# A hybrid retention and S5 decoder layer on eight cores: order of the S5 work in pass 1, a weight load in two blocks, Toeplitz loads and decode operands issued elsewhere

## The chip, the cores and the metric

One Trainium2 chip, all eight cores. Each core runs the same program on its own data. The metric is the device time in microseconds (us) of the slowest core for one execution; lower is better.

## The reference, cut to what matters

One layer of an inference step. Each core gets one prompt of 2048 tokens and 16 decode sequences of 8 tokens, which makes 17 tiles of 128 tokens (16 of the prompt and one of decode).

```python
h = rms_norm(x, norm1_g) * (1 + sc1) + sh1
q, k, v, g, u, gate_r, gate_s = jnp.split(h @ w_in, IN_SPLITS, axis=-1)
# retention: per chunk of 128 tokens
scores = jnp.einsum('bnihd,bnjhd->bnhij', qc, kc) * decay
out = scores @ v + (q @ r_prev) * q_in        # r_prev: state carried over chunks
ret = rms_normalize(out) * silu(g)
# S5: diagonal complex state space model, 32 groups of 16 channels and 64 states
bu = einsum('blgm,gpm->blgp', u, b_bar); h_l = lam_bar * h_(l-1) + bu_l
ssm = gelu(einsum('blgp,gmp->blgm', h, c).real + d * u)
ssm = ssm * sigmoid(ssm @ w_glu)
merged = sigmoid(gate_r) * (ret @ w_br) + sigmoid(gate_s) * (ssm @ w_bs)
x = x + gt1 * (merged @ w_out)
h2 = rms_norm(x, norm2_g) * (1 + sc2) + sh2
x = x + gt2 * (square(relu(h2 @ w_up)) @ w_down)
```

Outputs are the normalized rows of every tile, the retention states and the S5 states of the prompt and of the 16 decode sequences. The decode sequences start from given states.

## The kernel before

The program is written out by hand, an instruction stream for each engine with semaphores between them: `pe_program` (TensorE, in the profile PE), `act_program` (ScalarE, ACT), `dve_program` (VectorE, DVE), `pool_program` (GpSimd, POOL, which also issues the weight loads) and `sp_program` (SyncE, SP, which only issues DMAs). Each engine runs its stream in order, so the text of the program is the schedule. A name such as `ret_1` exists in several of these programs: each engine has its own share of the step.

**Start** (to about 100 us): modulation vectors, S5 tables, first tiles. **Pass 1** (`for T in range(3, NT)`, NT = 17; about 100 to 340 us) makes for each tile T the projections, the retention and half of the gates. PE runs in iteration T, in this order: `front_1(T+1)` (L703), `qk_1` (L729), `qkT_1(T-1)`, `vg_1` (L748), `scores_1(T-1)` (L807), `retT_1(T-2)` (L800), `u_1` (L760), `gate_1(T, 0)` (L774), `ret_1(T-1)` (L826 to L835; for the decode tile PD = 8 it is L842 and L846), the S5 products if there are any, `gate_1(T, 1)` (L774). DVE turns the scores into masked scores `Pm_1(T-1)` (L1876), which `ret_1(T-1)` needs. **Pass 2** (to about 570 us) makes branches, merge and output projection; **the feed-forward** (to the end) runs in groups of four tiles.

The S5 runs in eight sub-units s, two for every four prompt tiles. `S_IT = [7, 9, 12, 14, 16, 18, 20, 22]` gives the iteration in which each begins: `state_S5(s)` on PE (L914, products of the inputs into the states), a copy `Dsb_S5` on ACT (L1427), rotations on DVE and POOL. Two iterations later it ends: `state_S5(s)` on DVE (L1971, L1978, L1983) writes the operand `Sprev`, `out_S5(s)` on PE (L926, L931) makes the outputs in banks 2 and 3, and `gelu_S5(s)` on ACT (L1434) takes them out. So iterations 9, 14 and 16 both begin one and end another, iteration 11 only ends one, and 7 and 12 only begin one. PE's `out_S5` first waits for ACT's `ts_1(T, 0)` (L1397), which frees bank 2. In iteration 9 PE also has `ret_dec` (L853), which waits for ACT's copy of the decode retention (L1532).

SP's queue in iteration 6 (L2692 and after) is `load_x(10)` (L2549), `load_rot(8)` (L2554), `store_gt(2)` (L2641), `load_U8(0)` (L2598, the inputs that `state_S5(0)` reads in iteration 7) and `load_toep` (eight DMAs, L2628, the operands of the Toeplitz matrix). Both `load_U8(0)` and `load_toep` wait for `t_pool`, that is for the last S5 table that POOL makes (L2306). ACT's `toep_1(0)` reads the eighth Toeplitz load at the end of iteration 7.

POOL loads `wGr`, the 1024 columns of `w_in` for the first gate, with one DMA in iteration 13 (`cast_load`, L597), `wbr` in 14 and `wbs` in 16. The first reader of `wGr` is `gate_r(0)` (L1058), with which pass 2 begins.

In the feed-forward, the new retention state of decode sequence b is made in three steps: DVE's `Vm_F(b)` (L2211) masks v, PE's `state_dec(b)` (L1281) multiplies, DVE's `Rn_F(b)` (L2220) adds the old state. `state_dec(3)` waits for `Vm_F(3)`, and behind it on PE stands `down_F` of tile 3 (L1239). `end_F(T)` (L2232 and after) is DVE's work on a finished tile.

## Time and profile before

| | us |
|---|---|
| median of 3 executions (lowest, highest) | 1058.33 (1057.41, 1062.42) |
| the profiled execution | 1061.97 |
| its span, from first to last instruction, slowest core (5) | 1060.1 |
| spans of the eight cores | 1044.1 to 1060.1 |
| PE busy on core 5 | 974.1 (92%) |

A row of a timeline gives the start in us from the start of the span, the time taken, engine, line, operation and count; in brackets stands the idle time of the engine just before it and what ended it. "issue" means that the engine waited for nothing that the profile shows. Unless a group says otherwise, its rows are of core 5. The slowest core sets the metric, and which of cores 1, 2, 5 and 6 it is differs by a few us.

### The profile page before, as it was taken

How to read it: one execution, taken by the hardware profiler on the slowest of the kernel's cores; microseconds unless marked ns; L12 is line 12 of the kernel's file. 1: busy time of each engine (PE TensorE's matmuls, PEld its weight loads, DVE VectorE, ACT ScalarE, POOL GpSimd, SP SyncE). 2: the span in 40 equal slices, each digit the busy share in tenths (PEclk: the TensorE clock that was granted, in tenths of full speed). 3: DMA queues.
4: the chain of work that ended last, by engine and by line, in shares of the span. 5: the costliest groups of instructions: out<-in, count | busy, mean ns of one | idle time of the engine just before them, and what ended most of it. 6: DMA issues, size and time to landing. Idle time of an engine off the chain costs nothing.

```text
span 1060.1 us, 25795 instructions; the slowest of 8 cores (1044.1 to 1060.1 us)
## 1 busy us (share of the span) xinstructions
PE 974.1 (92%) x9348; PEld 607.4 (57%) x9348; DVE 528.9 (50%) x1022; ACT 399.7 (38%) x877; POOL 291.4 (27%) x276
## 2 busy tenths in 40 slices
PE   0278999999999899999999999999999999999997
PEld 0135767676767787777885444444444444444465
DVE  4774546866787488965654221332233223321332
ACT  1317776856665225544354520033102310232011
POOL 1766884544354135423334100000000000000000
PEclk9999999989999899999999999999999999999999
DMA  9998989779595987859899992510234014301331
GB/s 164 180 171 201 170 171 172 196 118 191 120 214 103 192 167 171 247 153 248 198 249 188 216 193 78 159 55 1 79 100 119 1 61 139 100 1 30 85 95 41
DMA packets 124347, 146.73 MB, mean 138 GB/s; under 512 B 53560, under 2 KB 83000, under 8 KB 124224
## 3 DMA queue, kind: packets, MB, share of 16 engines
q1 hardware_dynamic: 86592, 89.11, 29.8%
q0 software_dynamic: 30720, 45.62, 29.5%
q10 hardware_dynamic: 6912, 10.36, 2.8%
q8 instruction: 78, 1.28, 0.5%
q14 instruction: 45, 0.37, 0.1%
HBM read 148.46 MB, written 42.21 MB: 180 GB/s over the span
## 4 chain that ended last, share of the span: by engine, by line
PE 79%; DMA 12%; DVE 3%; issue 3%; ACT 2%; POOL 1%; SPq 0%; ACTq 0%; DVEq 0%; POOLq 0%
PE PS L1222 19%; PE PS L1239 17%; PE PS L729 5%; PE PS L748 5%; PE PS L774 5%; PE PS L1058 4%; PE PS L1102 4%; DMA arena<-w_in 4%; PE PS L1268 2%; PE PS L760 2%; PE PS L1144 2%; PE PS L1121 2%; DMA arena<-cols 1%; PE PS L1227 1%; ACT arena L1331 1%
## 5 line engine op out<-in xcount | busy, mean ns | idle before, releaser
L1222 PE MATMUL PS<-arena 128*128 128x512 bf16 x1024 | 222.2, 379 | 0.5 <-DVE arena L2101 0.5
L1239 PE MATMUL PS<-arena 128*128 128x512 bf16 x896 | 197.4, 381 | 0.0
L1222 PEld LDWEIGHTS PS<-arena 128*128 128x128 bf16 x1024 | 100.1, 98 | 120.8 <-issue 0.7
L1239 PEld LDWEIGHTS PS<-arena 128*128 128x128 bf16 x896 | 87.5, 98 | 103.6 <-issue 2.2
L2530 POOL TENSOR_TENSOR arena<-arena 128x1 f32<-128x1 f32 x17 | 9.6, 563 | 457.8 <-DVE arena L2239 432.2
L1630 ACT ACTIVATE arena<-PS 128x512 bf16<-128x512 f32 x136 | 80.1, 597 | 138.9 <-PE PS L1222 122.8
L2203 DVE TENSOR_TENSOR arena<-arena 128x512 bf16<-128x512 bf16 x136 | 57.2, 424 | 145.0 <-ACT arena L1630 144.7
L1331 ACT ACTIVATE arena<-PS,arena 128x128 bf16<-128x128 bf16 x256 | 92.9, 472 | 48.2 <-PE PS L703 28.3
L1636 ACT ACTIVATE arena<-arena 128x1024 bf16<-128x1024 f32 x16 | 16.9, 1056 | 224.0 <-DVE arena L2235 224.0
L2232 DVE TENSOR_TENSOR arena<-PS,arena 128x1024 f32<-128x1024 f32 x16 | 19.6, 1225 | 124.5 <-PE PS L1239 94.5
L729 PE MATMUL PS<-arena 128*128 128x512 bf16 x272 | 63.0, 386 | 9.7 <-DMA arena<-w_in 8.1
L1058 PE MATMUL PS<-arena 128*128 128x128 bf16 x1088 | 64.2, 219 | 7.3 <-issue 5.7
L2483 POOL TENSOR_TENSOR arena<-arena 128x1024 f32<-128x1024 f32 x17 | 44.5, 2615 | 85.5 <-DVE arena L2101 79.2
L1058 PEld LDWEIGHTS PS<-arena 128*128 128x128 bf16 x1088 | 61.4, 98 | 8.4 <-issue 8.3
L748 PE MATMUL PS<-arena 128*128 128x512 bf16 x272 | 61.6, 379 | 0.0
L1102 PE MATMUL PS<-arena 128*128 128x512 bf16 x272 | 61.3, 379 | 0.1
L2306 POOL TENSOR_TENSOR arena<-arena 128x16 f32<-128x16 f32 (+7 forms) x66 | 55.3, 838 | 8.5 <-POOL arena L2306 0.2
L774 PE MATMUL PS<-arena 128*128 128x128 bf16 x896 | 56.2, 222 | 1.4 <-issue 1.4
L703 PE MATMUL PS<-arena 128*128 128x128 bf16 x272 | 21.5, 224 | 38.6 <-DVE arena L1838 38.4
L774 PEld LDWEIGHTS PS<-arena 128*128 128x128 bf16 x896 | 52.5, 100 | 1.8 <-issue 1.5
L729 PEld LDWEIGHTS PS<-arena 128*128 128x128 bf16 x272 | 26.1, 99 | 39.4 <-issue 12.2
L748 PEld LDWEIGHTS PS<-arena 128*128 128x128 bf16 x272 | 25.7, 98 | 30.9 <-issue 2.1
(204 smaller groups left out, 1462.9 us busy)
## 6 DMA issues: line engine op xcount, KB each, us to landing
arena<-xin SPq DMA_DIRECT2D x34, 512.0 KB, 9.5
x1d<-arena SPq DMA_DIRECT2D x17, 512.0 KB, 7.8
arena<-x1d SPq DMA_DIRECT2D x17, 512.0 KB, 5.9
arena<-w_in POOLq DMA_DIRECT2D x4, 2048.0 KB, 39.8
arena<-w_ada POOLq DMA_DIRECT2D x8, 1024.0 KB, 14.7
arena<-w_up POOLq DMA_DIRECT2D x8, 1024.0 KB, 17.8
arena<-w_down POOLq DMA_DIRECT2D x4, 2048.0 KB, 54.4
yout<-arena SPq DMA_DIRECT2D x16, 512.0 KB, 3.5
```

Of the source, the lines that this page charges most:

```text
L729: ins = e.matmul(bank(j), lhsT=hT[:, k, :], rhs=wQK[:, k, j * 512:(j + 1) * 512], start=k == 0, stop=k == 7)
L748: ins = e.matmul(bank(2 + j), lhsT=hT[:, k, :], rhs=wVG[:, k, j * 512:(j + 1) * 512], start=k == 0, stop=k == 7)
L774: ins = e.matmul(bank(b)[:, mi * 128:(mi + 1) * 128], lhsT=wGs[:, k, m * 128:(m + 1) * 128], rhs=hT[:, k, :], start=k == 0, stop=k == 7)
L1058: ins = e.matmul(bank(hh)[:, mi * 128:(mi + 1) * 128], lhsT=wGr[:, k, m * 128:(m + 1) * 128], rhs=hT[:, k, :], start=k == 0, stop=k == 7)
L1102: ins = e.matmul(bank(out_bank(T) + hf), lhsT=mrg2[T % 2][:, k, :], rhs=wout[:, k, hf * 512:(hf + 1) * 512], start=k == 0, stop=k == 7)
L1222: ins = e.matmul(bank(2 + i % 4), lhsT=wup[pos // 4][:, k, pos % 4 * 128:(pos % 4 + 1) * 128], rhs=hTq[:, :, k, :], start=k == 0, stop=k == 7)
L1239: ins = e.matmul(bank(b + hf), lhsT=hid_of(g, j, f), rhs=wdn(f)[:, hf * 512:(hf + 1) * 512], start=n == 0 and f % 8 == 0, stop=n == 3 and ...
L1331: ins = e.activation(out=dst[:, k, :], in_=bankbf(b)[:, k * 128:(k + 1) * 128], func=AF.Identity, scale=scale_[:, k, 0:1], bias=shift_[:, ...
L1630: e.activation(out=rl2[i % 2], in_=bank(2 + i % 4), func=AF.Relu).then_inc(f_rl, 1)
L2203: e.tensor_tensor(out=hidc[pos], in0=rl2[i % 2], in1=rl2[i % 2], op=MUL).then_inc(f_hid, 1)
L2306: done(e.tensor_tensor(out=o, in0=a, in1=b, op=op))
L2483: e.tensor_tensor(out=x2[n % 2], in0=battn, in1=x2[n % 2], op=ADD).then_inc(p_x1, 1)
```

## The change

On PE, in an iteration that begins a sub-unit, `state_S5` now stands in front of `ret_1`; in one that ends a sub-unit, `out_S5` stands behind `gate_1(T, 1)`. ACT's `Dsb_S5` and `gelu_S5` are moved to match. On DVE, `state_S5` stands behind `Pm_1` and `gs_1`. The load of `wGr` is split into rows 0 to 511 in iteration 13 and rows 512 to 1023 in iteration 15. `load_toep` is the first thing that SP does in iteration 6. In the feed-forward, DVE runs `Rn_F(2)` and `Vm_F(3)` before `end_F(1)`.

```diff
 # pe_program, pass 1
                 gate_1(T, 0)
-                ret_1(T - 1)
-                if T in WST_IT:
-                    tables_wst(WST_IT.index(T))
                 if s_begun(T) is not None:
                     for j in range(2):
                         e.wait_ge(r_rt, 2 * T + 1 + j)
                     state_S5(s_begun(T), 0)
-                if s_ended(T) is not None:
-                    e.wait_ge(p_ts, n_g1(T) + 1)
-                    e.wait_ge(r_gs, T + 1)
-                    out_S5(s_ended(T), 2)
+                ret_1(T - 1)
+                if T in WST_IT:
+                    tables_wst(WST_IT.index(T))
...
                 gate_1(T, 1)
+                if s_ended(T) is not None:
+                    e.wait_ge(p_ts, n_g1(T) + 1)
+                    e.wait_ge(r_gs, T + 1)
+                    out_S5(s_ended(T), 2)
 # gate_r, down_pair
-                e.wait_ge(d_wG, 32)
+                e.wait_ge(d_wG, 48)
...
-                    e.wait_ge(d_wdn[c], 32 if c < 3 else 48)
+                    e.wait_ge(d_wdn[c], 32 if c < 3 else 64)
 # act_program, pass 1
+                if s_begun(T) is not None:
+                    Dsb_S5(s_begun(T), 0)
                 if T >= 1 and T - 1 != PD:
                     squares_1(T - 1)
...
-                if s_begun(T) is not None:
-                    Dsb_S5(s_begun(T), 0)
-                if s_ended(T) is not None:
-                    gelu_S5(s_ended(T), 2)
...
                     ts_1(T, 1)
                     store_ts(T)
+                if s_ended(T) is not None:
+                    gelu_S5(s_ended(T), 2)
 # dve_program, pass 1
                 rot_1(T)
-                if s_ended(T) is not None:
-                    state_S5(s_ended(T))
...
                 gs_1(T)
+                if s_ended(T) is not None:
+                    state_S5(s_ended(T))
 # dve_program, feed-forward
-                        if T != 1:
+                        if T not in (1, 2):
                             Rn_F(T)
                             if T % 4 < 3:
                                 Vm_F(T + 1)
-                        if T == 0:
-                            Rn_F(1)
-                            Vm_F(2)
+                        if T < 2:
+                            Rn_F(T + 1)
+                            Vm_F(T + 2)
                         end_F(T)
 # pool_program
                 if T == 13:
                     e.wait_ge(m_mmB, 8)
-                    cast_load(e, wGr, w_in, d_wG, 2560, 3584)
+                    cast_load(e, wGr[:, 0:4, :], w_in[0:512, :], d_wG, 2560, 3584)
+                if T == 15:
+                    cast_load(e, wGr[:, 4:8, :], w_in[512:1024, :], d_wG, 2560, 3584)
 # sp_program
+                if T == 6:
+                    load_toep()
                 if T + 4 < NT:
                     load_x(T + 4)
...
-                if T == 6:
-                    load_toep()
```

The engine streams differ at three places that matter. The first is PE's stream in iteration 9, from the end of `gate_1(9, 0)` to `front_1(11)` (L914 is `state_S5`, L842 and L846 are the decode tile's `ret_1`, L853 is `ret_dec`, L774 `gate_1`, L926 and L931 `out_S5`):

```order
+L914 MATMUL PS<-arena 64x64 [waits r_rt,d_U81]
+L914 MATMUL PS<-arena 64x64 x31
 L842 MATMUL PS<-arena 128x128 [waits r_Pm,r_vb,r_retf,d_R0b]
 L846 MATMUL PS<-arena 128x8 x16
```

```order
-L914 MATMUL PS<-arena 64x64 [waits r_rt,d_U81]
-L914 MATMUL PS<-arena 64x64 x31
+L853 MATMUL PS<-arena 128x128 [waits r_oTs,r_retT]
+L853 MATMUL PS<-arena 128x128 x3
+L774 MATMUL PS<-arena 128x128 [waits d_wG,r_uT]
+L774 MATMUL PS<-arena 128x128 x31
 L926 MATMUL PS<-arena 128x64 [waits p_ts,r_gs,s_f,t_Tp,t_CL]
 L926 MATMUL PS<-arena 128x64 x15
 L931 MATMUL PS<-arena 128x64 x32
```

`state_S5(1)` has moved ahead of the wait for the masked scores (`r_Pm`), and `ret_dec` follows the retention directly, where `out_S5(0)` stood between the two.

The second is DVE's stream in the same iteration, behind `rot_1(9)` (L1876 is `Pm_1(8)`, L1880 `gs_1(9)`, L1971 to L1983 `state_S5(0)`):

```order
 L1869 TENSOR_TENSOR arena<-PS,arena 128x4x64
+L1832 TENSOR_SCALAR arena<-arena 128x1 [waits n_sq,n_rs]
+L1876 TENSOR_TENSOR arena<-PS,arena 128x512 [waits r_bs,d_mask,r_brt]
+L1880 SCALAR_TENSOR_TENSOR arena<-arena,PS 128x512 [waits r_tg]
 L1971 MEMSET arena 128x16
```

The masked scores now come first, and `state_S5(0)` waits behind `gs_1(9)`, which itself waits for ACT (`r_tg`).

The third is SP's queue in iteration 6. Before:

```order
L2549 DMA arena<-xin 128x1024 [waits n_xn]
L2554 DMA arena<-k_rot 128x128 [waits r_rt]
L2641 DMA gtd<-arena 17x512 [waits m_evB]
L2598 DMA arena<-uTd 128x16x64 [waits d_uw,t_pool,t_CL]
L2628 DMA arena<-kdd 16x32x128 [waits d_kd,d_kz,t_pool]
L2628 DMA arena<-kdd 16x32x128 x7
```

Now (the lines are two higher in the changed kernel):

```order
L2630 DMA arena<-kdd 16x32x128 [waits d_kd,d_kz,t_pool]
L2630 DMA arena<-kdd 16x32x128 x7
L2551 DMA arena<-xin 128x1024 [waits n_xn]
L2556 DMA arena<-k_rot 128x128 [waits r_rt]
L2643 DMA gtd<-arena 17x512 [waits m_evB]
L2600 DMA arena<-uTd 128x16x64 [waits d_uw,t_pool,t_CL]
```

The eight Toeplitz loads have passed four DMAs; the load of `U8` for `state_S5(0)` (`uTd`) has gone from ahead of them to the place behind them and behind `load_x(10)`.

## Rows read from the trace of the kernel before

**Rows 1.** The page: the span, and a queue of instructions: packets, MB, share of 16 engines.

```profile
span 1060.1 us, 25795 instructions; the slowest of 8 cores (1044.1 to 1060.1 us)
...
q8 instruction: 78, 1.28, 0.5%
```

**Rows 2.** Spans and granted clock of cores.

```profile
core 2: 1058.6 us, clock 0.990
...
core 6: 1059.7 us, clock 0.989
```

**Rows 3.** PE timeline, iteration 9.

```profile
206.94 1.95 PE L774 MATMUL PS<-arena 128*128 128x128 bf16 x32
211.32 0.27 PE L842 MATMUL PS<-arena 128*128 128x128 bf16 x1 [2.42 <-DVE arena L1876]
...
213.53 1.07 PE L914 MATMUL PS<-arena 128*64 128x64 bf16 x32
```

**Rows 4.** DVE timeline, iteration 9.

```profile
206.40 1.11 DVE L1978 TENSOR_TENSOR arena<-arena 128x504 bf16<-128x504 f32 x1
...
210.17 0.68 DVE L1876 TENSOR_TENSOR arena<-PS,arena 128x512 bf16<-128x512 f32 x1
```

**Rows 5.** ACT timeline, iteration 9.

```profile
208.78 0.60 ACT L1358 ACTIVATE arena<-PS 128x512 f32<-128x512 f32 x1 [1.00 <-POOL arena L2392]
...
213.69 0.59 ACT L1532 COPY arena<-PS 128x512 f32<-128x512 f32 x1 [2.68 <-PE PS L846]
```

**Rows 6.** Stretches: length, busy time (count) of PE, PEld, DVE, ACT, POOL, granted clock, DMA share, GB/s.

```profile
211.30:218.10 6.80, 6.78 (x159) 6.47 (x160) 2.77 (x6) 3.14 (x5) 0.00 (x0) 0.50 0.34 22
...
675.50:678.90 3.40, 3.40 (x9) 1.21 (x8) 1.64 (x2) 0.00 (x0) 0.00 (x0) 0.50 0.91 298
```

**Rows 7.** Waits of PE in 150 to 520 us: us in total, times, longest.

```profile
PE PS L926 <- ACT arena L1397: 0.6, 1, 0.6
```

**Rows 8.** Waits of PE on core 2, 150 to 700 us.

```profile
PE PS L774 <- issue: 2.2, 1, 2.2
...
PE PS L926 <- ACT arena L1397: 2.0, 1, 2.0
```

**Rows 9.** PE timeline, iteration 14.

```profile
307.39 1.39 PE L774 MATMUL PS<-arena 128*128 128x128 bf16 x22 [1.40 <-issue]
```

**Rows 10.** POOL timeline and DMA issues: the load of `wGr`, KB, us to landing.

```profile
285.41 0.97 POOL L597 DMA_DIRECT2D arena<-w_in  x1
...
arena<-w_in POOLq DMA_DIRECT2D x1, 2048.0 KB, 21.9
```

**Rows 11.** PE and DVE timelines, feed-forward, tiles 2 and 3.

```profile
674.40 0.38 PE L1281 MATMUL PS<-arena 128*128 128x128 bf16 x4 [2.03 <-DVE arena L2211]
...
673.70 0.34 DVE L2211 TENSOR_SCALAR arena<-arena 128x512 bf16<-128x512 bf16 x1
```

**Rows 12.** SP timeline, iterations 6 and 7.

```profile
156.51 0.38 SPq L2598 DMA_DIRECT2D arena<-uTd  x1
157.10 13.31 SPq L2628 DMA_DIRECT2D arena<-kdd  x8
...
173.75 0.95 SPq L2598 DMA_DIRECT2D arena<-uTd  x1
```

**Rows 13.** DMA issues of 156.3 to 157 us and of 173.6 to 174 us: KB, us to landing.

```profile
arena<-uTd SPq DMA_DIRECT2D x1, 256.0 KB, 3.8
...
arena<-uTd SPq DMA_DIRECT2D x1, 256.0 KB, 16.4
```

**Rows 14.** PE timeline, iteration 7.

```profile
179.23 0.69 PE L914 MATMUL PS<-arena 128*64 128x64 bf16 x32
```

**Rows 15.** Core 6, PE timeline; cores 2 and 4, DMA issues: the second `uTd` load.

```profile
194.33 0.59 PE L807 MATMUL PS<-arena 128*128 128x128 bf16 x4 [5.28 <-ACT arena L1367]
...
arena<-uTd SPq DMA_DIRECT2D x1, 256.0 KB, 20.8
...
arena<-uTd SPq DMA_DIRECT2D x1, 256.0 KB, 5.9
```

## The prediction

> **What bounds the kernel now.** I read the page first, then the cores, PE's waits, and the timelines around each wait. The slowest core's span is 1060.1 us [rows 1], and core 5 is followed closely by 6 and 2 [rows 2]. PE is busy for 92% of it. Nearly all that is idle in the first 100 us is out of this change's reach, so what can be won lies in a few gaps of PE of 0.6 to 5 us each, and in what follows some of them: stretches in which the granted clock is 0.50, that is 1.2 instead of 2.4 GHz [rows 6]. The reader should look for four gaps. In iteration 9 PE stands idle for 2.42 us before the decode retention, waiting for DVE's masked scores [rows 3], and the clock is halved in the 6.8 us after it [rows 6]. In iteration 11 `out_S5` waits for ACT, 0.6 us on core 5 and 2.0 on core 2 [rows 7, 8]. In iteration 14 PE stops in the middle of 32 equal products, for 1.40 us on core 5 [rows 9] and 2.2 on core 2 [rows 8], with "issue" as the reason. In the feed-forward `state_dec(3)` waits 2.03 us for a DVE mask [rows 11], and the clock is halved for 3.4 us right behind it [rows 6].
>
> **The change part by part.** All prices are against core 5 of the profiled execution.
>
> *Iteration 9.* DVE's `state_S5(0)` begins at 206.40 and `Pm_1` follows at 210.17 [rows 4], so the five instructions take 3.77 us. With `Pm_1` ahead of them the masked scores are ready at about 206.5 + 0.7 = 207.2. PE finishes `gate_1(9, 0)` at 206.94 + 1.95 = 208.9 [rows 3], and `state_S5(1)` on PE, 0.69 us at the full clock [rows 14], now stands ahead of the retention. The gap of 2.42 goes whole, with 2.4 us to spare. What is late next: `ret_dec` now follows the retention directly and needs ACT's copy of its result, 0.59 us [rows 5], which can only begin when PE is through and ACT has copied the S5 products. That costs PE 0.6 to 1.2 us where before `out_S5` lay over it; I take 1.2. `out_S5(0)` itself needs DVE's `state_S5(0)`, which now starts behind `gs_1(9)`; that waits for ACT's tanh, ended at 208.78 + 0.60 = 209.4 [rows 5]. So the operands are ready at 209.4 + 0.6 + 3.8 = 213.8, and PE comes to them at about 208.9 + 0.7 + 2.2 (the retention, 211.32 to 213.53 [rows 3]) + 1.2 + 0.5 + 1.95 = 215.5. That hides it by 1.7 us. The clock: 6.8 us at half speed cost at most 3.4, and nothing if the short products there (eight columns each) are bound by something else, or if the clock falls all the same because the stretch stays thin. I take the middle, 1.7. Sum: -2.42 + 1.2 - 1.7 = **-2.9**, between -5.2 (no new wait, all of the clock) and -1.2 (the new wait whole, no clock).
>
> *Iteration 11 and the other S5 iterations.* `out_S5` behind 32 gate products of 1.95 us [rows 3] covers the wait for ACT: **-0.6**, up to -2.0 on core 2. `gelu_S5` is later by the same 2 us, and ACT's next `hT` copy by less; the scores which need that chain have over a microsecond of slack in the timeline, so I cost it at nothing. If that cover is gone it is worth up to 1.9 us in each of four iterations. The reordered products themselves cost nothing: the same instructions, the same shapes.
>
> *The load of `wGr`.* It is issued at 285.41 and lands 21.9 us later, at 307.3 [rows 10]; PE's stop ends at 307.39 [rows 9]. The stop is not a wait for it, since its first reader only opens pass 2. Instructions arrive by DMA too, 78 packets for 1.28 MB in one queue [rows 1], 16 KB each, and such a packet has to pass through engines that are full of this load. With half of it, the load is over near 285.4 + 11 to 15, so some 5 us before PE gets to the stop: **-1.4**. Bounds: nothing, if the stop has another cause, and 2.2 + 1.7 = 3.9 us as on core 2, where a half clock follows. The other half, issued at the end of POOL's iteration 15, has all of iteration 16 to land in before `gate_r(0)`, so the wait for 48 hides; if it came late, pass 2 would begin as much later. POOL pays one more issue of 0.97 us [rows 10], beside slack.
>
> The Trainium skill ("Runtime: NRT & Kernel Launch", Instruction fetch mechanics) says that the fetch of the next block goes on beside the current one and that crossing a boundary costs a bump "mostly hidden". By that rule this term would be nothing and the time 1.4 us higher. The trace speaks against the rule here: 1.40 us in the middle of a uniform row [rows 9].
>
> *Feed-forward.* `Rn_F(2)` and `Vm_F(3)` now run before `end_F(1)`. Their input, `state_dec(2)`, is over before the 64 products of `down_F` of tile 2 begin, and DVE, which had `end_F(1)` in front of the mask of 673.70 [rows 11], is free soon after; so the mask is ready many us before PE needs it. Gap **-2.03**, clock 3.4 us at 0.50 [rows 6] **-1.7**. `end_F(1)` is not delayed, since it waits longer than these two take for the store of tile 0. On other cores the gap is 0.6 to 0.9.
>
> *SP's queue, the part that costs.* The Toeplitz loads do not start much sooner. They wait, like `load_U8(0)`, for POOL's last table; that load went out at 156.51 and they at 157.10 [rows 12], so now they begin about 156.5. But SP stands in that wait with `load_x(10)`, `load_rot(8)`, `store_gt(2)` and `load_U8(0)` behind it, and issuing the eight takes 13.31 us [rows 12]. `U8(0)` was issued at 156.51 and landed 3.8 us later [rows 12, 13]. Now it takes about the place that `U8(1)` had, issued at 173.75 and landed 16.4 us later, at 190.1 [rows 12, 13]. PE reads it in iteration 7, at 179.23 [rows 14] and now 0.6 sooner. The later it lands, the longer PE stands, with `ret_1(6)` and `gate_1(7, 1)` behind it. Two things pull it forward: the Toeplitz packets start some 2 us sooner with `U8(0)` not ahead of them, and `U8(0)` no longer waits for anything of iteration 7. On core 4 the same load took 5.9 us, on core 2 20.8 us [rows 15]. The difference is whether the 1 MB load of old states (`R0b`), which POOL issues in iteration 7, joins in before the packets are through. Bounds on core 5: nothing (landed before 178.6) and 190.1 - 178.6 = 11.5 us plus 3.4 of clock. I take landing at about 181, nearer to core 4's case since the packets have the 2 us head start, so **+2.5**, plus 0.5 for a half clock that may follow: **+3.0**.
>
> On core 6 the late Toeplitz loads cost 5.28 us in iteration 8 [rows 15], which goes; there the late `U8(0)` takes its place.
>
> **Sum.** -2.9 - 0.6 - 1.4 - 3.7 + 3.0 = -5.6, so core 5's span is 1054.5. Core 2 comes out alike: 1058.6 - 2.9 - 2.0 - 3.9 - 0.9 = 1048.9, plus up to 9 for its slower loads. The profiled execution is 1061.97, 1.9 above its span and 3.6 above the median. 1054.5 + 1.9 - 3.6 = 1052.8; I say **1052.6**, 0.5% below 1058.33. A difference under 0.5%, that is 5.3 us, is about what a measurement of this kernel cannot tell from none.
>
> **The rivals.**
>
> *U8(0) comes in time* (0.26). The head start and an early issue let it land before 178.6 on every core that matters, as on core 4. Then the sum is -8.6, and 1049.7; with the whole clock of iteration 9 back, 1048.0. For it: 5.9 us on core 4. Against it: four of the eight cores are like core 5 or worse, and the slowest sets the time.
>
> *U8(0) is late, slower than before* (0.17). It lands as `U8(1)` did: core 5 stands idle for 11.5 us and pays 3.4 of clock, +14.9 - 8.6 = +6.3, and 1064.6. It decides from 8.6 - 1.7 = 6.9 us of idle time on, that is from a landing later than 185.5. On core 2, with 20.8 us, it would be 1066 to 1068. For it: SP's place in the queue is just this one. Against it: `U8(0)` itself is no longer among the packets ahead.
>
> The Trainium skill ("DMA: Bandwidth & Descriptors", Queues, rings and completion order) says that a DMA engine serves its rings in turn, a packet at a time. By that rule a load that is overtaken by the 1 MB one drags to the end of it, which is this rival. The 3.8 and 16.4 us of the same 256 KB [rows 13] agree.
>
> *The gain of iteration 9 does not come* (0.15). The wait moves to `ret_dec`, or to the mask and old states whose loads are pushed back by SP's queue, and the clock falls all the same. Then 2.9 is missing: 1055.5. For it: the stretch stays full of products of eight columns.
>
> **How the numbers follow.** My forecast has 0.42, of which 0.24 lies below 1053.0 (faster by over 0.5%) and 0.18 above. Faster: 0.24 + 0.26 + 0.02 = 0.52. Same: 0.18 + 0.13 = 0.31. Slower: 0.17. The range leaves out the lowest part of the first rival and most of the second: 1046 to 1062. The forecast's own range is 1050 to 1057.
>
> **What would show it.** Right: no wait of L842 for the masked scores in iteration 9 and a new one of about 1 us at L853; no L926 wait for L1397; L774 without a stop in iteration 14; no L1281 wait of 2 us. The loss would be an idle time of PE before L914 in iteration 7, with `uTd` as its releaser, and it differs from core to core. Wrong: if that idle time is over 7 us on the slowest core; or if L774 still stops in iteration 14, then the load was not its cause; or if PE stands before L835, L914 or L703 in iterations 12 to 16 for the later `gelu` and `hT`.

## The result, and the profile after

| | before | after |
|---|---|---|
| median of 20 executions each, us | 1059.01 | 1055.67 |
| ratio | | 0.9964 (95% interval 0.9948 to 0.9981) |
| the profiled execution, us | 1061.97 | 1050.5 |
| its slowest core's span | 1060.1 | 1048.5 |

The ratio makes the gain 3.8 us, with an interval of 2.0 to 5.5. The ratio and the means of core spans leave out the executions in which the cores of one die ran at a lower clock and took longer, and the profiled execution of `u_split` (below) is one of these, in its cores 4 to 7. The profiled execution of before lies 3.6 us above the median of its first three, and that of after is the shortest of its kernel, so the two spans differ by 11.6 us and overstate the gain threefold. A second series against before, on another occasion (`ctl`, below), gave 0.9989 (0.9962 to 1.0016).

Which core is slowest changes from execution to execution, so the maximum over eight is a coarse measure. Where single microseconds matter I also give the **mean of the eight core spans**, averaged over a kernel's executions and against the same mean of before in the same batch; its standard error is 0.3 to 0.8 us. By it the change is worth -4.2 ± 0.5 us (from `ctl`).

The page of after, and the spans of cores 1 and 5, now the two shortest:

```profile
span 1048.5 us, 25732 instructions; the slowest of 8 cores (1035.9 to 1048.5 us)
...
q8 instruction: 78, 1.28, 0.5%
```

```profile
core 1: 1035.9 us, clock 0.996
...
core 5: 1038.7 us, clock 0.997
```

**Iteration 9.** The PE timeline of core 5, which answers to [rows 3]:

```profile
206.96 1.95 PE L774 MATMUL PS<-arena 128*128 128x128 bf16 x32
208.84 0.69 PE L914 MATMUL PS<-arena 128*64 128x64 bf16 x32
209.52 0.22 PE L842 MATMUL PS<-arena 128*128 128x128 bf16 x1
...
212.52 0.83 PE L853 MATMUL PS<-arena 128*128 128x128 f32 x4 [0.93 <-ACT arena L1534]
213.15 3.42 PE L774 MATMUL PS<-arena 128*128 128x128 bf16 x32
216.40 0.63 PE L926 MATMUL PS<-arena 128*128 128x64 bf16 x16
```

And DVE's, which answers to [rows 4]:

```profile
206.45 0.68 DVE L1876 TENSOR_TENSOR arena<-PS,arena 128x512 bf16<-128x512 f32 x1
209.06 0.69 DVE L1880 SCALAR_TENSOR_TENSOR arena<-arena,PS 128x512 f32<-128x512 f32 x1 [1.94 <-ACT arena L1358]
...
213.40 0.69 DVE L1993 TENSOR_TENSOR arena<-arena 128x512 f32<-128x512 f32 x1
```

The masked scores (L1876) begin at 206.45 instead of 210.17, so L842 waits for nothing, on all eight cores. Its place is taken by the wait of `ret_dec` (L853), 0.93 us on every core. The S5 operands are ready at 214.1 and needed at 216.4. The half clock is shorter. The stretch with granted clock 0.50 was 3.4 or 6.8 us long on every core of before, 5.5 in the mean; now three cores have one, each of 3.4 (here core 5):

```profile
212.80:216.20 3.40, 3.40 (x33) 3.34 (x32) 1.35 (x4) 1.14 (x8) 0.95 (x1) 0.50 0.47 31
```

**The other waits that were to go.** In iteration 14 the gate products run through (core 5), where [rows 9] had a stop of 1.40. That stop stood on all eight cores of before, 1.40 to 3.04 us long and 2.2 in the mean, with 2.1 us of half clock behind it in the mean; now one core stops there, in `out_S5` (L931), for 0.49. In the feed-forward the mask is ready 9.8 us before PE comes to it, where [rows 11] had 2.03 us of waiting:

```profile
297.11 1.95 PE L774 MATMUL PS<-arena 128*128 128x128 bf16 x32
...
654.61 0.39 PE L1281 MATMUL PS<-arena 128*128 128x128 bf16 x4
```

```profile
644.46 0.35 DVE L2211 TENSOR_SCALAR arena<-arena 128x512 bf16<-128x512 bf16 x1
```

**U8(0).** SP's queue on core 5, and PE's reader in iteration 7, which answer to [rows 12, 14]:

```profile
154.84 6.40 SPq L2630 DMA_DIRECT2D arena<-kdd  x8
161.34 0.73 SPq L2551 DMA_DIRECT2D arena<-xin  x1
...
163.46 0.53 SPq L2600 DMA_DIRECT2D arena<-uTd  x1
```

```profile
177.52 0.70 PE L914 MATMUL PS<-arena 128*64 128x64 bf16 x32 [0.50 <-DMA arena<-uTd]
```

The eight Toeplitz issues take 6.40 us instead of 13.31, so `U8(0)` goes out at 163.5, where [rows 12]'s second load had gone out at 173.75, and it lands 13.8 us later. On all eight cores it lands 10.1 to 13.8 us after its issue (3.1 to 5.1 before), and here that is just in time.

**A stop that I had not foreseen.** In iteration 12 PE waits before a product of `mod_B` (L870) for the last of three `w_ada` loads. It does so on cores 2, 3, 4, 6 and 7, for 3.4 to 4.6 us; before, on core 0 for 0.97 and nowhere else for over 0.4. Core 6, PE's timeline, and the stretch behind the stop:

```profile
255.03 1.00 PE L870 MATMUL PS<-arena 128*128 128x17 bf16 x32 [4.64 <-DMA arena<-w_ada]
```

```profile
255.00:258.40 3.40, 3.14 (x38) 1.75 (x40) 1.23 (x6) 0.00 (x0) 0.55 (x1) 0.50 0.74 197
```

The half clock stands in iteration 12 on the same five cores, 3.4 or 6.8 us long, 3.0 us in the mean of eight. Before, it stood there on none. Part of what iteration 9 won is given back here. The queues of the same core show what the load meets:

```profile
214.74 2.74 POOL L597 DMA_DIRECT2D arena<-w_ada  x3
```

```profile
214.86 0.36 SPq L2606 DMA_DIRECT2D ysd<-arena  x1
215.31 0.82 SPq L2551 DMA_DIRECT2D arena<-xin  x1
218.55 0.34 SPq L2556 DMA_DIRECT2D arena<-k_rot  x1
219.04 0.64 SPq L2600 DMA_DIRECT2D arena<-uTd  x1
```

On core 1, without a stop:

```profile
216.10 0.36 SPq L2606 DMA_DIRECT2D ysd<-arena  x1
216.55 5.01 SPq L2551 DMA_DIRECT2D arena<-xin  x1
221.66 4.40 SPq L2556 DMA_DIRECT2D arena<-k_rot  x1
226.21 0.53 SPq L2600 DMA_DIRECT2D arena<-uTd  x1
```

The three `w_ada` loads were issued from 214.9 on core 1. There SP's store of `yg(0)` goes out 1.2 us behind them and SP's later issues drag, the `U8(2)` load to 226.2. The last `w_ada` load lands 27.9 us after the first is issued. On core 6 SP's store goes out 0.1 us behind, its queue runs free, and the `w_ada` loads need 40.2 us. Cores fall into two groups, 28 to 32 us and 38.5 to 40.2. Before it was 28.6 to 37.6, and there the store stood 4.9 us ahead of the loads on every core. From the first of the three issues until PE comes to L870 it is 34 to 35 us now and was 33 to 38 before, so the stop comes from the time that the loads take, and not from less room for them.

### The profile page after: what moved, and what is told of

Read it like the earlier page. It is cut to its first block, busy times and chain, and to the rows that moved or that the text cites. A ratio compares the mean times of both kernels' runs of the same rounds, so it can differ in the third digit from the quotient of the medians.

```text
span 1048.5 us, 25732 instructions; the slowest of 8 cores (1035.9 to 1048.5 us)
## 1 busy us (share of the span) xinstructions
PE 967.2 (92%) x9284; PEld 605.8 (58%) x9348; DVE 523.6 (50%) x1022; ACT 400.1 (38%) x877; POOL 289.6 (28%) x277
## 4 chain that ended last, share of the span: by engine, by line
PE 82%; DMA 7%; DVE 4%; issue 4%; POOL 1%; ACT 1%; DVEq 0%; SPq 0%; POOLq 0%; ACTq 0%
PE PS L1222 20%; PE PS L1239 18%; PE PS L748 5%; PE PS L729 5%; PE PS L774 5%; PE PS L1058 5%; DMA arena<-w_in 4%; PE PS L1102 4%; PE PS L1268 3%; PE PS L760 2%; PE PS L1121 2%; PE PS L1144 2%; PE PS L1227 1%; DMA arena<-cols 1%; PE PS L1254 1%
## 5 line engine op out<-in xcount | busy, mean ns | idle before, releaser
L1222 PE MATMUL PS<-arena 128*128 128x512 bf16 x1024 | 222.2, 379 | 0.5 <-DVE arena L2101 0.5
L1239 PE MATMUL PS<-arena 128*128 128x512 bf16 x875 | 193.4, 379 | 1.1
L1222 PEld LDWEIGHTS PS<-arena 128*128 128x128 bf16 x1024 | 100.0, 98 | 120.8 <-issue 0.7
L2232 DVE TENSOR_TENSOR arena<-PS,arena 128x1024 f32<-128x1024 f32 x16 | 19.6, 1224 | 122.7 <-PE PS L1239 92.3
L729 PE MATMUL PS<-arena 128*128 128x512 bf16 x255 | 59.9, 389 | 11.2 <-DMA arena<-w_in 8.6
L1058 PE MATMUL PS<-arena 128*128 128x128 bf16 x1088 | 64.3, 219 | 5.9 <-issue 5.6
L2485 POOL TENSOR_TENSOR arena<-arena 128x1024 f32<-128x1024 f32 x17 | 44.3, 2607 | 84.3 <-DVE arena L2101 77.1
L1058 PEld LDWEIGHTS PS<-arena 128*128 128x128 bf16 x1088 | 61.4, 98 | 6.9 <-issue 6.8
L748 PE MATMUL PS<-arena 128*128 128x512 bf16 x267 | 61.8, 385 | 0.6 <-issue 0.3
L1102 PE MATMUL PS<-arena 128*128 128x512 bf16 x256 | 57.9, 379 | 1.1 <-issue 0.2
L703 PE MATMUL PS<-arena 128*128 128x128 bf16 x272 | 21.5, 224 | 38.2 <-DVE arena L1838 38.0
L774 PE MATMUL PS<-arena 128*128 128x128 bf16 x896 | 55.8, 221 | 0.0
L774 PEld LDWEIGHTS PS<-arena 128*128 128x128 bf16 x896 | 52.4, 99 | 0.1
L729 PEld LDWEIGHTS PS<-arena 128*128 128x128 bf16 x272 | 26.4, 100 | 39.8 <-issue 13.0
## 6 DMA issues: line engine op xcount, KB each, us to landing
arena<-w_up POOLq DMA_DIRECT2D x8, 1024.0 KB, 17.4
```

The source lines that it names most:

```text
L729: ins = e.matmul(bank(j), lhsT=hT[:, k, :], rhs=wQK[:, k, j * 512:(j + 1) * 512], start=k == 0, stop=k == 7)
L748: ins = e.matmul(bank(2 + j), lhsT=hT[:, k, :], rhs=wVG[:, k, j * 512:(j + 1) * 512], start=k == 0, stop=k == 7)
L774: ins = e.matmul(bank(b)[:, mi * 128:(mi + 1) * 128], lhsT=wGs[:, k, m * 128:(m + 1) * 128], rhs=hT[:, k, :], start=k == 0, stop=k == 7)
L1058: ins = e.matmul(bank(hh)[:, mi * 128:(mi + 1) * 128], lhsT=wGr[:, k, m * 128:(m + 1) * 128], rhs=hT[:, k, :], start=k == 0, stop=k == 7)
L1102: ins = e.matmul(bank(out_bank(T) + hf), lhsT=mrg2[T % 2][:, k, :], rhs=wout[:, k, hf * 512:(hf + 1) * 512], start=k == 0, stop=k == 7)
L1222: ins = e.matmul(bank(2 + i % 4), lhsT=wup[pos // 4][:, k, pos % 4 * 128:(pos % 4 + 1) * 128], rhs=hTq[:, :, k, :], start=k == 0, stop=k == 7)
```

## The experiments

All are against before in the same batch. "Mean" is the mean of the eight core spans against that of before. Batch 1 (`u_s5`, `u_toep`, `u_split`, `a_ada7`) ran on one chip, the other eight kernels on another, in two batches (`ctl`, `u_ff`, `o_s5` and `c_ada_toep`; then `e_x14`, `c_base`, `c_dec` and `c_one`).

| kernel | edit | ratio (95%) | mean, us |
|---|---|---|---|
| `ctl` | the changed kernel | 0.9989 (0.9962 to 1.0016) | -4.2 ± 0.5 |
| `u_s5` | S5 order undone | 0.9994 (0.9969 to 1.0018) | -2.6 ± 0.5 |
| `u_toep` | Toeplitz loads undone | 0.9953 (0.9929 to 0.9977) | -5.7 ± 0.5 |
| `u_split` | `wGr` in one load | 0.9979 (0.9951 to 1.0007) | -3.2 ± 0.8 |
| `u_ff` | feed-forward order undone | 0.9967 (0.9941 to 0.9994) | -3.6 ± 0.3 |
| `o_s5` | before + S5 order alone | 0.9986 (0.9959 to 1.0012) | -2.2 ± 0.5 |
| `a_ada7` | last `w_ada` load sooner | 0.9953 (0.9929 to 0.9977) | -6.7 ± 0.5 |
| `e_x14` | `load_x(14)` sooner | 0.9946 (0.9927 to 0.9966) | -7.2 ± 0.4 |
| `c_ada_toep` | `a_ada7` and `u_toep` | 0.9925 (0.9900 to 0.9951) | -7.7 ± 0.5 |
| `c_base` | the same again | 0.9925 (0.9898 to 0.9951) | -8.0 ± 0.5 |
| `c_dec` | `c_base`, `ret_dec` later | 0.9920 (0.9892 to 0.9948) | -7.6 ± 0.6 |
| `c_one` | `c_base`, `wGr` in one load | 0.9935 (0.9918 to 0.9952) | -6.6 ± 0.5 |

Stages of the profiled executions, mean of eight cores in us (a stage begins with the first L729 product of the iteration; pass 2 with the first of L1058, the feed-forward with that of L1222). `c_ada_toep` and `c_base` are the same kernel, and by them a stage of one profiled execution is good to about 1 us:

| | to it. 9 | it. 9 to 12 | it. 13 to pass 2 | pass 2 | feed-forward |
|---|---|---|---|---|---|
| before | 197.5 | 76.4 | 67.6 | 225.2 | 485.2 |
| after | 196.2 | 74.4 | 64.1 | 225.5 | 483.6 |
| `ctl` | 200.0 | 74.1 | 64.2 | 224.3 | 484.9 |
| `u_s5` | 197.4 | 78.3 | 64.8 | 225.1 | 484.3 |
| `o_s5` | 195.4 | 77.7 | 66.0 | 225.6 | 484.7 |
| `a_ada7` | 199.0 | 72.4 | 64.2 | 225.1 | 485.0 |
| `c_ada_toep` | 195.9 | 73.6 | 64.3 | 225.2 | 486.5 |
| `c_base` | 196.8 | 72.4 | 64.6 | 224.2 | 483.6 |
| `c_dec` | 196.9 | 75.2 | 64.7 | 224.8 | 483.7 |
| `c_one` | 198.3 | 72.3 | 66.0 | 224.8 | 483.5 |

### Undoing one part each

**The order of the S5 work.** The moved lines of the change's diff, put back in PE's, ACT's and DVE's programs:

```diff
                 gate_1(T, 0)
+                ret_1(T - 1)
...
                     state_S5(s_begun(T), 0)
-                ret_1(T - 1)
...
+                if s_ended(T) is not None:
+                    out_S5(s_ended(T), 2)
...
                 gate_1(T, 1)
-                if s_ended(T) is not None:
-                    out_S5(s_ended(T), 2)
```

> The changed kernel with the S5 order of PE, ACT and DVE put back. Theory (the S5 order moves the store of yg(0) and the load of x(13) onto the three w_ada loads of iteration 9, and makes the new stop of PE at L870): the stop before L842 of about 2.4 us is back on all cores, L926 waits 0.6 to 2 us for ACT in iteration 11, no wait at L853, and the L870 wait for w_ada is under 1 us on every core; time 0.996 to 0.999 of before. Rival (the L870 stop comes from SP's new queue in iteration 6, or merely from pass 1 being shorter): L870 still waits 3 to 5 us for w_ada on several cores.

The L842 wait is back, 2.4 to 2.5 us on all cores, L853 waits for nothing, and the half clock of iteration 9 is back at 5.1 us in the mean. Waits on PE of core 0, 180 to 330 us:

```profile
PE PS L870 <- issue: 3.9, 1, 3.9
PE PS L842 <- DVE arena L1876: 2.5, 1, 2.5
```

`w_ada` makes PE wait 1.2 us on core 1 and nowhere else, so that stop comes with the new order. On cores 0 and 6 PE stops at L870 as well, for 3.9 and 1.8 us, but with "issue" as the reason. In iteration 11 L926 waits for ACT again, for 0.65 to 3.47 us on three cores. The stage of iterations 9 to 12 takes 78.3 us, the longest of all. The ratio of 0.9994 lies just outside the 0.996 to 0.999 that I expected.

**The Toeplitz loads.**

```diff
-                if T == 6:
-                    load_toep()
                 if T + 4 < NT:
...
+                if T == 6:
+                    load_toep()
```

> The changed kernel with the Toeplitz loads back behind load_U8(0). Theory (the move is worth nothing in a usual run and takes away the late eighth load of a core like core 6 before): no L914 wait in iteration 7, the L870 wait for w_ada of 3 to 5 us stays on several cores, time 0.995 to 0.999 of before, as the change. Rival (SP's new queue pushes loads into iterations 9 and 10): the L870 wait is gone and the time is 0.992 to 0.995.

No core waits before L914 in iteration 7, and L870 waits for `w_ada` on five cores, for 1.8 to 5.0 us, so that stop does not need the early loads. The kernel is not slower than the changed one, rather faster: 0.9953 and -5.7 us against -4.2 on the other chip. The early loads buy nothing here.

**The load of `wGr`.**

```diff
-                    cast_load(e, wGr[:, 0:4, :], w_in[0:512, :], d_wG, 2560, 3584)
-                if T == 15:
-                    cast_load(e, wGr[:, 4:8, :], w_in[512:1024, :], d_wG, 2560, 3584)
+                    cast_load(e, wGr, w_in, d_wG, 2560, 3584)
```

> The changed kernel with wGr in one load in iteration 13. Theory (instruction fetch behind the 2 MB load): a stop in iteration 14 of 1.4 to 3 us with no releaser on all cores, now in the middle of out_S5 (L926 or L931), or of gate_1, with a half clock on some; time 0.997 to 1.000 of before. Rival (the stop came from the S5 products packed together): no stop over 0.5 us in iteration 14 and the same time as the change.

PE stops in iteration 14 again, for 0.86 to 2.49 us on seven cores, now in `out_S5` (L931). The profiled execution also shows how large the cost of `U8(0)` can be. It lands 24.1 us after its issue on core 1, and PE stands there for 11.3 us. Waits on PE of core 1, 150 to 330 us:

```profile
PE PS L914 <- DMA arena<-uTd: 11.3, 1, 11.3
...
PE PS L931 <- issue: 1.0, 1, 1.0
```

**The feed-forward.**

```diff
-                        if T not in (1, 2):
+                        if T != 1:
                             Rn_F(T)
...
-                        if T < 2:
-                            Rn_F(T + 1)
-                            Vm_F(T + 2)
+                        if T == 0:
+                            Rn_F(1)
+                            Vm_F(2)
```

> The changed kernel with the old order in the feed-forward. If my term holds, PE waits 0.6 to 2.1 us at L1281 for the mask on every core, with a half clock of 3.4 us behind it, the mean of the core spans is 1.5 to 3.7 us over the changed kernel's, and the time as much. The rival, that the clock costs nothing there, expects 0.6 to 2 us.

The wait is back on all cores, 0.57 to 1.01 us on seven and 1.79 on core 4, and no core has a half clock behind it:

```profile
666.07 0.38 PE L1281 MATMUL PS<-arena 128*128 128x128 bf16 x4 [1.79 <-DVE arena L2211]
```

The mean is 0.6 ± 0.5 us over `ctl`, and the stage of the feed-forward is no longer than `ctl`'s (484.7 against 484.9). My term of 3.7 fell. The rival's 0.6 to 2 us is fitted at its lower end only, and no effect at all is not excluded.

### One part alone, and the change again

**Before with the new S5 order alone**; the diff is that of `u_s5` the other way round, on the kernel before.

> The kernel before with the new order of the S5 work alone. If this order carries the gain and also makes the late w_ada load, the L842 wait goes on all cores, L853 waits 0.9 us, L870 waits 2 to 5 us for w_ada on several cores, L774 still stops 1 to 2.5 us in iteration 14, and the time is 1 to 3 us under before. The rival, that the w_ada stop needs the early Toeplitz loads too, expects no L870 wait here.

**The changed kernel itself:**

> The changed kernel itself, beside the others of this batch. Ratio to before 0.995 to 0.998. The late third w_ada load is a property of this order, not of one execution: PE waits before L870 in iteration 12 for 2 to 5 us on some three to six cores, never on all; if it shows on no core, the stop seen in the first trace was chance. Idle before L914 in iteration 7 for uTd between 0 and 6 us, on other cores than before.

In `o_s5` PE waits for `w_ada` on seven cores, for 2.6 to 5.9 us, though the Toeplitz loads stand where they stood. So the rival fell, and the S5 order makes the stop by itself. In iteration 14 PE still stops on seven cores, for 0.6 to 2.4 us, but in L931 and not in L774. Core 6, 150 to 320 us:

```profile
PE PS L870 <- DMA arena<-w_ada: 5.9, 1, 5.9
PE PS L853 <- ACT arena L1534: 1.0, 1, 1.0
```

Its iterations 9 to 12 take 77.7 us against 76.4 of before: the stop takes back what the order wins there. In `ctl`, whose ratio of 0.9989 is above the 0.995 to 0.998 that I expected, the stop stands on cores 4, 5 and 7 (5.3, 2.9 and 3.5 us). `U8(0)` makes PE wait on cores 1, 2 and 6, for 9.9, 5.3 and 3.7 us; I had expected 6 at most. Core 1:

```profile
188.15 1.07 PE L914 MATMUL PS<-arena 128*64 128x64 bf16 x32 [9.94 <-DMA arena<-uTd]
```

```profile
188.20:191.60 3.40, 3.40 (x56) 3.34 (x57) 0.75 (x4) 2.21 (x10) 0.00 (x0) 0.50 0.33 74
```

That load went out at 170.5 and took 17.4 us; POOL's 1 MB load of old states joined in at 174.5. This meeting alone does not set the length: on core 7 of `e_x14` `U8(0)` went out at 171.0, the 1 MB load at 174.1, and `U8(0)` took 7.3 us.

### The two stops that the change makes

**The last `w_ada` load an iteration sooner.**

```diff
+                if T == 8:
+                    load_adaB(7)
...
                     load_adaB(6)
-                    load_adaB(7)
```

> The changed kernel with the last of the three w_ada loads issued by POOL in iteration 8 and not in iteration 9. Theory: the L870 wait for w_ada in iteration 12 is gone on all cores, 3.4 to 4.6 us and a half clock on those that had it; time 0.991 to 0.994 of before, 2 to 5 us below the change. Rival (the DMA engines are full from 190 to 260 us whatever the order): the wait turns up elsewhere, at L842 for the old states in iteration 9 or at L870 in iteration 11 or 12, and the time is that of the change.

No core waits for `w_ada` in iteration 12, and iterations 9 to 12 take 72.4 us against 74.1 to 74.4, so by this execution the stop costs 1.7 to 2.0 us in the mean of the cores. The same edit gives 72.4 in `c_base` and 73.6 in `c_ada_toep`, so the size is uncertain by about 1 us. The ratio of 0.9953 misses the 0.991 to 0.994 that I expected.

**`load_x(14)` ahead of the store.**

```diff
                 if T + 4 < NT:
                     load_x(T + 4)
+                if T == 10:
+                    store_yg(0)
...
-                if s_ended(T) is not None:
+                if s_ended(T) is not None and T != 9:
                     store_yg(s_ended(T))
```

> The changed kernel with one SP step moved: load_x(14) is no longer behind store_yg(0), so it goes out some 7 us sooner, ahead of the three w_ada loads instead of beside them. If the stop at L870 comes from this 0.5 MB lying in the same window, the last w_ada load lands 28 to 35 us after the first is issued, on all cores, the L870 wait is under 1 us everywhere, and the mean of the core spans is 1 to 3 us under that of the changed kernel (against before: -5 to -7 us). If it comes from the loads behind (U8(2), w_glu), the landing stays at 38 to 40 us and the wait at 3 to 5 us on several cores.

On core 7, SP's queue and the wait:

```profile
212.28 2.05 SPq L2551 DMA_DIRECT2D arena<-xin  x1
218.66 0.36 SPq L2606 DMA_DIRECT2D ysd<-arena  x1
222.34 0.34 SPq L2556 DMA_DIRECT2D arena<-k_rot  x1
222.84 0.48 SPq L2600 DMA_DIRECT2D arena<-uTd  x1
```

```profile
PE PS L870 <- DMA arena<-w_ada: 5.1, 1, 5.1
```

The load of `x` did go out 6 us before `w_ada`. The `w_ada` loads still take 34.6 to 41.9 us, 37.5 in the mean of eight against 39.5 on the stopped cores of after, and PE waits 0.1 to 5.1 us on all cores. The 0.5 MB of `x` explain at most two of some nine microseconds. My theory of the cause fell. What goes with the long course is the number of packets under 512 B in the window of the three loads: 5,600 to 6,300 on the stopped cores of after and on all of this kernel, 2,600 to 3,000 on the others of after, 2,200 to 4,100 in before. It doesn't decide alone: four cores of `ctl` have 5,200 to 5,800 and take 33 to 37 us. The store of `yg(0)` and the load of `U8(2)` are both made of such packets; where SP's queue runs free, both lie in the window. No run separated the two. The kernel is nevertheless 3.0 us better than `ctl` in the mean, each against before in its own batch. Its profiled execution has no long wait for `U8(0)` (0.8 at most, against 9.9), in a part of the program that the edit doesn't touch, and whether it shortens the rest stays open.

**Both stops taken away.** The diffs of `a_ada7` and `u_toep` together, run twice:

> The two stops that the change left or made, both taken away: the last w_ada load goes out an iteration sooner, and the Toeplitz loads stand behind U8(0) again. If each stop is worth its idle time on the cores where it stands, no L870 wait on w_ada and no L914 wait in iteration 7 on any core, the mean of the core spans 2 to 3 us under the changed kernel's in this batch, and the time 1.5 to 3 us under. The rival, that the early Toeplitz loads were buying something, expects a wait before L807 in iteration 8 of 3 to 5 us on one or two cores and no gain over the changed kernel.

> The same kernel as c_ada_toep, a second time, as the base of the two that follow: ratio to before 0.992 to 0.996, no L870 wait for w_ada in iteration 12, no L914 wait in iteration 7.

Both times the ratio was 0.9925, and the mean -7.7 and -8.0 us; the first is 3.5 us under `ctl`, of the same batch. No core waits for `w_ada` in iteration 12 or for `uTd` in iteration 7. One core had the old wait of L807 in iteration 8 in the second run (core 0, 4.99 us), none in the first. Of the 56 cores profiled with the Toeplitz loads in their old place, two have this wait; of the 56 with the early loads none has it. So the early loads may well remove a wait, a rarer one than the one they make.

**`ret_dec` behind the second gate half.**

```diff
-                if T == PD + 1:
-                    ret_dec()
...
                 gate_1(T, 1)
+                if T == PD + 1:
+                    ret_dec()
```

> c_base with ret_dec behind gate_1(9, 1). The 1.95 us of gate products lie over ACT's copy, so the L853 wait of 0.93 us goes on every core; the half clock at iteration 9 goes or stays short. The result of ret_dec is 2 us later for DVE, which I expect to have slack. The mean of the core spans 0.5 to 2 us under c_base. The rival, that the norm behind it then delays the front of iteration 11, expects a new wait of 1 us or more before L703 or L826 in iterations 10 and 11 and no gain.

The L853 wait goes everywhere, and the time doesn't move (-7.6 ± 0.6 against -8.0 ± 0.5). On six cores PE now stops inside the gate products instead, for 0.5 to 2.0 us, with "issue" as the reason. In iterations 9 to 11 such stops add up to 3.9 us per core here, against 1.0 in `c_base` and 1.5 in `c_ada_toep`. Core 7:

```profile
209.94 0.22 PE L774 MATMUL PS<-arena 128*128 128x128 bf16 x1
212.16 3.27 PE L774 MATMUL PS<-arena 128*128 128x128 bf16 x31 [2.00 <-issue]
215.22 0.91 PE L853 MATMUL PS<-arena 128*128 128x128 f32 x4
```

**`c_base` with `wGr` in one load**; the diff is that of `u_split`.

> c_base with wGr in one load again. If the stop of the gate products in iteration 14 is bound to the size of this load, it stops there 0.9 to 2.5 us on most cores, and the mean of the core spans is 1 to 2.5 us over c_base.

PE's L931 in iteration 14, core 5 of `c_one`, and core 3 of `c_base`:

```profile
303.27 0.32 PE L931 MATMUL PS<-arena 64*128 64x64 bf16 x10
306.24 0.77 PE L931 MATMUL PS<-arena 64*128 64x64 bf16 x22 [2.65 <-issue]
```

```profile
300.81 0.32 PE L931 MATMUL PS<-arena 64*128 64x64 bf16 x10
302.16 0.50 PE L931 MATMUL PS<-arena 64*128 64x64 bf16 x22 [1.03 <-issue]
```

The stop is 1.1 to 2.65 us long on seven cores with one load; with two it is 0.8 to 1.0 on four. The mean is 1.4 ± 0.7 us higher, and so is the stage from iteration 13 to pass 2 (66.0 against 64.6). The stop stands between the same two products, the tenth and the eleventh of 32, in both kernels: it belongs to a place in the program, and undividing the load makes it longer.

What PE stops for can be seen in the DMA packets. In the 0.1 us from 303.9 of `c_one`'s core 5, a little over 2 us before the stop ends, stands one packet of the instruction queue, of 16 KB:

```profile
q8 instruction: 1, 0.02, 58.2%
```

So it is everywhere. From 150 to 345 us the 14 profiled executions have 229 stops of PE over 0.6 us with "issue" as the reason, and each ends 0.8 to 1.7 us after such a packet has passed; of all other products 11% start at that distance from one. In iteration 14 the packet comes 14.2 to 16.7 us after the first L729 product in `c_one`, and 12.0 to 15.0 us after it in `c_base`. As far as packets can show it, these stops are waits for instructions. How the load delays the packet is less clear than I had thought: on all eight cores of before the 2 MB had landed when the stop ended, by 0.1 to 6.6 us. Core 0 of before, the load, its time to landing and the stop:

```profile
282.75 0.97 POOL L597 DMA_DIRECT2D arena<-w_in  x1
...
arena<-w_in POOLq DMA_DIRECT2D x1, 2048.0 KB, 16.8
...
305.78 2.50 PE L774 MATMUL PS<-arena 128*128 128x128 bf16 x22 [2.42 <-issue]
```

The load was through at 299.5, and the packet passed at 303.5.

## Why the prediction came out as it did

The forecast was 1052.6, a gain of 0.5%; measured is 0.36% (0.19 to 0.52). The sign and most mechanisms were right, but one mechanism was missing and three terms were mis-sized, partly in opposite directions: the loss by `U8(0)` and the gain in the feed-forward were put too high, the gain at `wGr` too low. That the total came within 2 us of the measured gain is in part luck.

- **Iteration 9 (-2.9).** Held: the wait of 2.42 us went, and the new one at L853 was 0.93 us for 1.2. Of half clock 4.2 us went in the mean of the cores (5.5 to 1.3), at most 2.1 us of time, where I took 1.7. The far bound of -5.2 was added up wrong: no new wait and all of the clock make -2.42 - 3.4 = -5.8.
- **What the S5 order costs later.** This step failed. I followed the later `gelu_S5` to PE's scores and costed it at nothing, but not to SP: `store_yg(0)` waits for it, and with it stand the loads of `x`, `k_rot` and `U8(2)`. The store had been 4.9 us ahead of POOL's `w_ada` loads, and now it goes out 0.1 us behind the first of them or later, and the three loads take 38.5 to 40.2 us on five cores where they had taken 37.6 at most. The outcome is 3.4 to 4.6 us of idle time on five cores of the profiled run, with the half clock behind it. `o_s5` shows that the S5 order alone does it, and the kernels without this stop are 0.5 to 2.0 us shorter in iterations 9 to 12 than after and `ctl`, in the mean of the cores (`a_ada7`, `c_base`, `c_ada_toep`). Why the load takes 38 rather than 30 us is shown only as far as the two groups of cores go.
- **Iteration 11 (-0.6, -2.0 on core 2).** Held: no core waits for ACT before `out_S5` in iteration 11 of after's profile. In other profiled executions with the new order it was seen again, 0.6 to 1.8 us on 9 of 88 cores (1.4 and 1.8 in `c_ada_toep`), against 0.5 to 2.0 on six of eight before.
- **`wGr` (-1.4).** The sign held, and the size under the new order (1.4 ± 0.7). It is not always removed; on the cores of `c_base` the stop is a third as long in the mean as in `c_one` (0.5 against 1.4 us). But I had again priced one core, and the shortest stop: the mean of before was 2.2 us with 2.1 us of half clock behind. The stage from iteration 13 to pass 2 shrank by 3.5 us, the most of all stages; part of that comes with the S5 order, which alone brings it from 67.6 to 66.0 (`o_s5`). That PE waits for instructions held. That the packet must pass through engines full of this very load did not, at least as worded, since on every core of before the load had landed before the stop ended. The Trainium skill ("Runtime: NRT & Kernel Launch", Instruction fetch mechanics) calls the cost of crossing a block "mostly hidden"; the stops of 1.4 to 3.0 us on all eight cores of before go against it, and their absence on seven cores of after agrees with it.
- **Feed-forward (-3.7).** The mechanism was right and the size wrong. The row that I priced, 2.03 us and 3.4 us of half clock, was that of one core in one execution. The others had 0.56 to 0.92 and no half clock behind it. I had written these gaps down and used one of them only in core 2's sum. Measured are 0.6 ± 0.5 us in the mean.
- **`U8(0)` late (+3.0).** The mechanism held, and the size is a distribution. In the seven profiled executions with the early Toeplitz loads (56 cores) the idle time before L914 lies between 0 and 11.3 us, 1.4 us in the mean (0.9 without `u_split`). By the term's own range that was covered, but its issue time was wrong: 161 to 171 us instead of about 173.75. The eight issues begin only 0.6 us sooner against PE's progress, as I had said, but without `U8(0)` ahead of them they run in 6.0 to 7.8 us on all 56 cores; behind it they take 6.7 to 18.8, 12.5 in the middle. The load then took 7 to 24 us against 3 to 5 before. The Trainium skill ("DMA: Bandwidth & Descriptors", Queues, rings and completion order) has each engine serve its rings in turn, packet by packet; a small-packet load of 256 KB that takes 17.4 us beside POOL's 1 MB agrees, and the 7.3 us of the same pair on core 7 of `e_x14` show that this is not the whole account.
- **The rivals.** "U8(0) is late, slower than before" happened on single cores (9.6 to 11.3 us on three of the 56, over the 6.9 from which it decides) and not often enough to set the median. "The gain of iteration 9 does not come" fell as worded, yet its result, part of the gain given back, came by way of iteration 12.

## What to carry to other kernels

When work is moved on a compute engine, follow its result into the DMA queues as well: the store that waits for it, everything behind that store in its queue, and what big load on another queue it will now run beside. Price a gap from all cores, not from the core that happened to be slowest in the profile. A change whose parts pull both ways should be taken apart: here dropping one part and moving one load gives 1053.7 and 1052.6 us where the change gave 1055.7 to 1058.7, a gain of 0.75% over before instead of 0.1 to 0.4%.

## What the hardware showed

- A difference of a microsecond in the order of two issues goes with two different courses. Where the first of POOL's three 1 MB loads was 0.65 us or more ahead of SP's store, the store took 19.6 to 21.5 us and the loads 28 to 32; where it was 0.12 us ahead, the store took 3.2 to 3.6 us and the loads 38.5 to 40.2 (after, eight cores). In all seven kernels with the new S5 order and the three loads together it is 27.9 to 32.4 us on the 12 cores of the first kind and 33.3 to 44.3 on the other 44.
- The half clock follows many of the gaps. It was 5.5 us per core in iteration 9 before and 1.3 after, and 0 in iteration 12 before and 3.0 after. In iteration 14 of before it stood behind the five stops of 2.2 to 3.0 us, and not behind the three of 1.4 to 1.9.
- PE stops with "issue" as the reason in the middle of equal products, at the same product on different cores, and goes on 0.8 to 1.7 us after a 16 KB packet of instructions has passed (229 of 229 stops over 0.6 us): 2.65 us in `c_one`; 2.00 in `c_dec`, ended at 212.16, with a 1 MB load of POOL in flight from 192.2 to 212.9. Removing a semaphore wait next to one of them, 0.93 us on every core, gained nothing that could be measured, and these stops grew by 2.4 to 2.8 us per core in its place.
